# Two transformer blocks in one kernel: x behind the memory panels, late loads of the state-space B matrices, small transposes moved into ffn0

## The chip, the core and the metric

One core of one Trainium2 chip. The metric is the device time of one execution in microseconds (us). In the text PE is TensorE, ACT ScalarE, DVE VectorE, POOL GpSimd and SP SyncE.

## The reference

Two blocks run one after the other on a sequence x of 512 tokens and 1024 channels, in float32. The first block is two layers of feed-forward, attention and feed-forward; the second has a state-space mixer (s5). Cut to what the beginning of the kernel prepares:

```python
def swiglu(x, w_gu, w_down):
    g, u = jnp.split(x @ w_gu, 2, axis=-1)
    return (jax.nn.silu(g) * u) @ w_down
...
# first_block, layer 0
x = layer_norm(DN_ALPHA * x + 0.5 * swiglu(x, ffn_w_gu[layer, 0], ffn_w_down[layer, 0]), ...)
# memory_attention of each layer
k, v = jnp.split(mem @ w_mem_kv, 2, axis=-1)
# s5_direction of the second block: depends on parameters alone up to the recurrence
step = jnp.exp(log_step)[:, None]
lam_bar = jnp.exp(lam * step)
b_bar = ((lam_bar - 1.0) / lam)[..., None] * lax.complex(b_re, b_im)
```

## The kernel before

**Panels.** Nearly all weights are used as panels: 128 output channels by 1024 input channels (512 KB). SP loads panel p into one of four slots of `raw` (`load`, L608); ACT rounds it to the high half (`cast`, L1569, into one of two slots of `wh`), DVE subtracts to get the low half (`rest`, L2097, `wl`), and PE adds high times high, high times low and low times high into one of four PSUM banks (`panel`, L759 and L764; `pair`, L786, does the first two panels of a stage as its input tiles come in one by one). The slot for panel p is loaded once `rest` of panel p - 4 is done. `cast` of panel p waits until PE has finished panel p - 2. Each stage has a number of panels: "mem" has 8 (keys and values of the memory, for both layers), then comes "ffn0" with 68: 16 up-panels, 8 down-panels, 16 up, 8 down, 12 up, 8 down.

**The beginning, by engine.** SP issues IDENT, the memory `MN`, memory panels 0 to 3, then x (`XN`, L658, 2 MB), panels 4 and 5, fifteen small vectors (L662, the first is `ln_g`), panels 6 and 7 and then ffn0's panels. PE transposes the memory (L1148), runs memory panels 0 to 2, and from there on a table, `X_BEHIND`, puts the transposes of the eight tiles of x (`x_t`, L1159, into banks 4 to 7) behind panels 2 to 7. Then it transposes the vectors (`COL`, `POS`: L1168 to L1170), the memory values (`MV` to `VM`: L1180) and the state-space parameters (L1189 to L1193), and starts ffn0. For each tile of x, ACT copies out the high half (`XH`, L1789) and DVE a plain copy and the low half (`XT`, L2406, and `XL`, L2407).

**The state-space parameters.** DVE computes them in a chain of some sixty small steps on 128x48 numbers (`s5_parameters`, L2306 to L2350). Each waits for the one before; in the middle ACT computes two sines. The chain starts once the transposed parameters are there (L2417) and ends in `f_ready`. POOL, which issued the loads of these parameters (L2868 to L2875), waits for `f_ready` and then builds powers, `BB` (L2858 to L2861), `PC`, `PB`, and for each of six tiles (`tile`) the matrices `BK` and `SW`. A tile ends with the copy at L2921, which raises `bk_ready`.

**Fills.** Between parts of ffn0, PE does a fill (`s5_fill`, L1030 and L1037): 16 transposes and 32 small matmuls on what POOL has built for tile t. Fill 0 stands behind the first 16 up-panels, fill 1 behind the down-panels that follow, and so on. POOL's next tile needs the results of the fill before. PE runs its program in order, so a fill whose `bk_ready` is late stops the panels behind it.

```python
def s5_fill(t):                       # PE
    pe.wait_ge(bk_ready, t + 1)
    ...
def x_t(k):                           # PE
    if k == 0: pe.wait_ge(x_in, 16)
```

Of the kernel before, what the change touches and what calls it, by code (L numbers as in the profile page):

```python
# [16 lines left out]
P = 128  # L17
# [125 lines left out]
S5_LOADS = 13  # L143
# [8 lines left out]

X_BEHIND = ((), (), (0,), (1,), (2, 3), (4,), (5,), (6, 7))
# [11 lines left out]
def program(nc, A, C, out, scratch):  # L165

    ctx = ExitStack()
    with ctx:
# [580 lines left out]
        def _(pe):  # L749
# [423 lines left out]
            for layer in range(2):
                for j in range(2):
                    pe.wait_ge(*taken_at("mem", 4 * layer + 2 + j))
                    if layer == 0 and j == 0:
                        pe.wait_ge(tr_done, 1)
                        pe.wait_ge(x_split, 8)
                    for m in range(MT):
                        mm = pe.transpose(ps[:, 4 + 2 * layer + j, m * P:(m + 1) * P], MV[:, 2 * layer + j, m * P:(m + 1) * P], IDENT[:])  # L1180
                    mm.then_inc(tr, 1)
# [6 lines left out]
            for r in range(2):
                pe.transpose(ps[:, 4, r * S5G:(r + 1) * S5G], LAMN[:, r, :], IDENT[0:S5G, 0:S5G])  # L1189
            pe.matmul(ps[:, 4, 2 * S5G:3 * S5G], DSEL, LSN, start=True, stop=True)  # L1190
            pe.transpose(ps[0:S5H, 4, 3 * S5G:4 * S5G], DN, IDENT[0:S5G, 0:S5G]).then_inc(s5_tr, 1)
            for n in range(12):
                mm = pe.transpose(ps[:, 5 + n // 4, (n % 4) * P:(n % 4 + 1) * P], CN[:, n // 6, n % 6].rearrange("p d q -> p (d q)"), IDENT[:])  # L1193
                if n % 4 == 3:
                    mm.then_inc(s5_tr, 1)
# [365 lines left out]
        def _(act):  # L1561
# [16 lines left out]
            def ffn(stage, fill):  # L1578
                off, f0 = 0, 22 * int(stage[3])
                at = 0  # L1580
                for c, nf in enumerate(CHUNKS):
                    for a, b in zip(UP_PARTS[c], UP_PARTS[c][1:]):
                        with act.Fori(a, b) as i:
                            for f in range(2):
# [5 lines left out]
                                cast(p + 3, i)  # L1590
                        fill(at)
# [191 lines left out]
            for layer in range(2):  # L1783
                for j in range(4):
                    k = 4 * layer + j
                    take("mem", k, KM[:, layer, j, :] if j < 2 else MV[:, 2 * layer + j - 2, :], n=M)
                    for e in X_BEHIND[k]:
                        act.wait_ge(tr, 5 + e)
                        act.activation(XH[:, e, :], ps[:, 4 + e % 4, :], ACT.Copy).then_inc(in_hi, 1)  # L1789


            act.wait_ge(tr_done, 1)
            act.activation(CS[:].rearrange("p k e -> p e k"), COL[:, 96 + 101:96 + 117].rearrange("p (e k) -> p e k", e=2), ACT.Silu).then_inc(cs_ready, 1)
            for b, parts in enumerate((((0, 4, 1.0),), ((4, 2, 1.0), (6, 2, -1.0)), ((8, 4, -1.0),))):
                act.wait_ge(s5_tr, 2 + b)
                col = 0
                for r0, n, sign in parts:
                    ins = act.activation(CR[:].rearrange("p r g h -> p (r g h)")[:, r0 * P:(r0 + n) * P], ps[:, 5 + b, col:col + n * P], ACT.Copy, scale=sign)
                    col += n * P
                ins.then_inc(cr_out, 1)  # L1800
# [290 lines left out]
        def _(dve):  # L2091
# [7 lines left out]
            def ffn(stage, fill):  # L2099
                off = 0  # L2100
                at = 0
                for c, nf in enumerate(CHUNKS):
                    for a, b in zip(UP_PARTS[c], UP_PARTS[c][1:]):
                        with dve.Fori(a, b) as i:
                            for f in range(2):
# [1102 lines left out]
```

## Time and profile before

| | |
|---|---|
| median of 3 runs | 2656.57 us (2655.57 to 2660.14) |
| the profiled execution | 2663.71 us |
| its span in the trace | 2661.9 us |
| mean granted clock of TensorE | 0.97 of full |
| PE busy in the span | 2537.7 us (95%) |
| other engines busy | DVE 1448.5, POOL 1047.0, ACT 949.7 us |

The span runs from the first to the last instruction of the core. In a timeline each row has the start and the duration in us, the engine, the line, the operation and the tiles (written <- read). A bracket behind it gives the time that the engine stood idle ahead of it and what ended that. Durations of one matmul overlap those of its neighbours, so the distance of the starts is what counts.

### The profile page before, as it was taken

What the parts mean: (1) busy time and instruction counts of PE and PEld (TensorE: products, weight loads), DVE (VectorE), ACT (ScalarE), POOL (GpSimd) and SP (SyncE); (2) the same over time, 40 slices, a digit from 0 to 9 for tenths busy, and PEclk for the clock granted to TensorE, in tenths of its full rate; (3) what the DMA queues carried; (4) which work ended last, traced back from release to release, by engine and by line L of the source; (5) the groups of instructions that cost most, each with busy time, mean ns of one, the idle gap of its engine ahead of it and who ended that gap; (6) DMA issues with size and microseconds to landing.
All of it is one profiled execution on the core that took longest, in us unless ns stands there. A gap on an engine that the chain in (4) does not pass through costs nothing.

```text
span 2661.9 us, 34283 instructions
## 1 busy us (share of the span) xinstructions
PE 2537.7 (95%) x12622; PEld 2033.8 (76%) x12622; DVE 1448.5 (54%) x2049; ACT 949.7 (36%) x1483; POOL 1047.0 (39%) x698
## 2 busy tenths in 40 slices
PE   6999999898999999999999999889999999988998
PEld 6877887556788887788888777678888877776786
DVE  5545556564755645455554568464333354894453
ACT  3223224454432223332212588453222243353222
POOL 1887884102759943224541412173112054020400
PEclk8999999999999999999999999999999988999999
DMA  7345445311434455244542311245333326333231
GB/s 186 95 113 143 132 125 133 92 31 32 127 107 146 142 146 132 87 130 124 157 123 87 111 46 37 72 109 156 114 103 103 90 93 168 128 130 101 85 91 62
DMA packets 438840, 292.03 MB, mean 110 GB/s; under 512 B 34339, under 2 KB 420186, under 8 KB 435258
## 3 DMA queue, kind: packets, MB, share of 16 engines
q1 hardware_dynamic: 421770, 212.38, 28.3%
q0 software_dynamic: 16944, 77.93, 9.6%
q8 instruction: 83, 1.36, 0.2%
q14 instruction: 43, 0.35, 0.0%
HBM read 272.50 MB, written 20.92 MB: 110 GB/s over the span
## 4 chain that ended last, share of the span: by engine, by line
PE 78%; DVE 7%; POOL 6%; ACT 3%; DMA 2%; issue 2%; SPq 1%; DVEq 0%; ACTq 0%; POOLq 0%
PE ps L759 36%; PE ps L764 18%; PE ps L813 5%; PE ps L786 4%; PE ps L971 2%; PE ps L959 1%; DVE wl L2097 1%; POOL NS L2859 1%; POOL NS L2858 1%; POOL SW L2861 1%; PE ps L1338 1%; PE ps L986 1%; PE ps L1102 1%; DMA raw<-in_ffn_w_gu 1%; ACT wh L1569 1%
## 5 line engine op out<-in xcount | busy, mean ns | idle before, releaser
L2097 DVE TENSOR_TENSOR wl<-raw,wh 128x1024 fp32r<-128x1024 f32 x376 | 625.3, 1664 | 938.3 <-ACT wh L1569 935.2
L1569 ACT ACTIVATE wh<-raw 128x1024 fp32r<-128x1024 f32 x385 | 408.1, 1060 | 1370.6 <-PE ps L764 1177.9
L759 PE MATMUL ps<-XH,wh 128*128 128x512 f32 x1848 | 726.8, 393 | 1.9 <-ACT wh L1569 1.9
L759 PE MATMUL ps<-XL,wh 128*128 128x512 f32 x1848 | 721.3, 390 | 0.0
L764 PE MATMUL ps<-XH,wl 128*128 128x512 f32 x1848 | 457.2, 389 | 0.0
L759 PEld LDWEIGHTS ps<-XH,wh 128*128 128x128 f32 x1848 | 348.4, 189 | 79.2 <-issue 4.2
L759 PEld LDWEIGHTS ps<-XL,wh 128*128 128x128 f32 x1848 | 348.3, 188 | 74.1 <-issue 2.2
L764 PEld LDWEIGHTS ps<-XH,wl 128*128 128x128 f32 x1848 | 346.8, 188 | 72.4 <-issue 0.4
L759 PE MATMUL ps<-HH,wh 128*128 128x512 f32 x528 | 208.2, 394 | 0.0
L759 PE MATMUL ps<-HL,wh 128*128 128x512 f32 x528 | 206.6, 391 | 0.0
L2967 POOL TENSOR_TENSOR NS<-AW,CS 128x2048 f32<-128x2048 f32 x32 | 116.8, 3651 | 216.9 <-PE ps L1050 207.6
L764 PE MATMUL ps<-HH,wl 128*128 128x512 f32 x528 | 134.0, 393 | 0.7 <-DVE wl L2097 0.7
L764 PEld LDWEIGHTS ps<-HH,wl 128*128 128x128 f32 x528 | 98.9, 188 | 23.8 <-DVE wl L2097 1.7
L759 PEld LDWEIGHTS ps<-HL,wh 128*128 128x128 f32 x528 | 99.2, 188 | 22.6 <-issue 1.0
L759 PEld LDWEIGHTS ps<-HH,wh 128*128 128x128 f32 x528 | 99.2, 188 | 22.5 <-issue 1.0
L2821 POOL COPY ACC<-XT 128x512 f32<-128x512 f32 x6 | 3.7, 616 | 263.3 <-DVE XT L2158 263.3
L786 PE MATMUL ps<-XH,wh 128*128 128x512 f32 x188 | 84.2, 448 | 21.9 <-ACT XH L1649 10.3
L2968 POOL TENSOR_TENSOR NS<-NS 128x1024 f32<-128x1024 f32 x32 | 101.6, 3176 | 2.5
L2116 DVE TENSOR_TENSOR HL<-HF,HH 128x512 f32 x88 | 89.7, 1019 | 11.3 <-DVE HF L2114 0.7
L3042 POOL DMA_DIRECT2D BS<-s_b x12 | 6.6, 559 | 221.1 <-PE ps L1102 181.3
L2948 POOL TENSOR_TENSOR XL<-O,XH 128x512 fp32r<-128x512 f32 x16 | 20.6, 1290 | 171.8 <-ACT XH L1775 171.8
L1743 ACT ACTIVATE PR<-PR,NB 128x512 f32<-128x512 f32 (+3 forms) x144 | 79.0, 550 | 20.4 <-DVE NB L2362 19.7
(494 smaller groups left out, 3986.4 us busy)
## 6 DMA issues: line engine op xcount, KB each, us to landing
raw<-in_ffn_w_gu SPq DMA_DIRECT2D x176, 512.0 KB, 3.8
raw<-in_ffn_w_down SPq DMA_DIRECT2D x64, 512.0 KB, 3.6
AW<-in_ada_w POOLq DMA_DIRECT2D x24, 1024.0 KB, 7.6
raw<-in_ffn_w_down SPq DMA_DIRECT2D x32, 384.0 KB, 3.2
BS<-s_b POOLq DMA_DIRECT2D x12, 1024.0 KB, 5.8
raw<-in_odd_w_in SPq DMA_DIRECT2D x24, 512.0 KB, 3.7
raw<-in_even_w_in SPq DMA_DIRECT2D x22, 512.0 KB, 4.4
s_w<-SW POOLq DMA_DIRECT2D x12, 512.0 KB, 6.6
```

Source lines behind the costliest of these rows:

```text
L759: pe.matmul(ps[:, p % 4, 0:n], wh[:, p % 2, k * P:(k + 1) * P], x[:, k, 0:n], start=k == 0 and x is hi, stop=False)
L764: mm = pe.matmul(ps[:, p % 4, 0:n], wl[:, p % 2, k * P:(k + 1) * P], hi[:, k, 0:n], start=False, stop=k == nk - 1)
L786: return pe.matmul(ps[:, (p + e) % 4, 0:n], w[:, (p + e) % 2, c * P:(c + 1) * P], x[:, c, 0:n], start=c == 0 and w is wh and x is hi, stop ...
L813: return pe.matmul(ps[:, (p + e) % 4, :], w[:, (p + e) % 2, k * P:(k + 1) * P], x[:, k, :], start=k == 0 and w is wh and x is HH, stop=k = ...
L959: mm = pe.transpose(ps[:, bank, col:col + P], PR[:, s, POFF[q] + kb * P:POFF[q] + (kb + 1) * P], IDENT[:])
L971: mm = pe.matmul(ps[e * HD:(e + 1) * HD, 7, kb * P:T], vals(kb, e), PT[:, e, at:at + T - kb * P], start=kb == 0, stop=kb == TT - 1)
L1569: act.activation(wh[:, p % 2, :], raw[:, p % 4, :], ACT.Copy).then_inc(w_hi, 1)
L1743: ins = act.activation(PR[:, s, POFF[t]:POFF[t] + (t + 1) * P], PR[:, s, POFF[t]:POFF[t] + (t + 1) * P], ACT.Exp, bias=NB[:, s, t:t + 1], ...
L2097: dve.tensor_tensor(wl[:, p % 2, :], raw[:, p % 4, :], wh[:, p % 2, :].bitcast(F32), ALU.subtract).then_inc(w_lo, 1)
L2116: dve.tensor_tensor(HL[:, k, :], HF[:, f:f + 1, :], HH[:, k, :].bitcast(F32), ALU.subtract).then_inc(h_ready, 1)
L2967: step(pool.tensor_tensor(prod, AW[:, n % 2], CS[:, :, e:e + 1].broadcast_to([P, KD, 2 * P]), ALU.mult))
L2968: step(pool.tensor_tensor(prod[:, 0:4], prod[:, 0:4], prod[:, 4:8], ALU.add))
```

## The change

It touches only the beginning and the first sixteen panels of ffn0.

- SP: x is issued ahead of memory panel 7 and behind the vectors and panel 6, where it was issued ahead of panel 4.
- POOL: the loads of the state-space B matrices (`BN`, four of 192 KB) are issued once the other nine parameter loads and x have landed. The wait for them moves behind the powers, to where `BB` is computed.
- PE: the state-space transposes come behind memory panel 3; all eight `x_t` come behind memory panel 7; the transposes of the vectors come inside ffn0 behind its fourth panel, those of the memory values behind its twelfth; ffn0's first pair waits for `XH` and `XL` apart.
- DVE: `s5_parameters` begins behind the low halves of memory panels 0 to 5. The low halves of the next four panels stand inside it at four set places, and the copies of x ahead of the wait for the sines. `COL`, `POS` and `VM` are copied inside ffn0.
- ACT: it also makes the plain copy of the odd tiles of x, and no longer waits for the vectors ahead of ffn0.

```diff
@@ tables
-S5_LOADS = 13
+S5_LOADS, S5_EARLY = 13, 9
-X_BEHIND = ((), (), (0,), (1,), (2, 3), (4,), (5,), (6, 7))
@@ SP (sync)
             for j in range(8):
-                if j == 4:
+                if j == 7:
                     sp.dma_start(XN[:], A["x"][0].rearrange("(t p) d -> p t d", p=P)).then_inc(x_in, 16)
                 load("mem", j, 0, rows(A["w_mem_kv"][j // 4])[:, :, (j % 4) * P:(j % 4 + 1) * P])
                 if j == 5:
...
@@ PE, split_at and ffn
+                if stage == "ffn0":
+                    return lambda k: ((in_hi, 5 + k), all_of(k))
...
                             for j in (2, 3):
                                 panel(stage, j, 0, XH, XL)
+                                if no == 0 and j == 3:
+                                    columns_t()
                             a = 1
+                            if no == 0:
+                                with pe.Fori(1, 3) as i:
+                                    for j in range(4):
+                                        panel(stage, off + j, i, XH, XL)
+                                values_t()
+                                a = 3
@@ PE, s5_fill
                 pe.wait_ge(bk_ready, t + 1)
+                if t == 0:
+                    pe.wait_ge(vm_ready, 4)
@@ PE, x_t and the beginning
-                if k < 4:
-                    pe.wait_ge(mem_split, k + 1)
-                else:
+                if k >= 4:
                     pe.wait_ge(x_split, k - 3)
...
+            pe.wait_ge(setup, 2)
             for k in range(KD):
                 panel("mem", k, 0, MH, ML, n=M, need=(lambda c: (mem_split, c // 2 + 1)) if k == 0 else None)
-                for e in X_BEHIND[k]:
-                    x_t(e)
-            pe.wait_ge(col_in, 16 * COL_LOADS)
-            pe.wait_ge(x_split, 5)
...
-            pe.wait_ge(s5_in, 16 * S5_LOADS)
-            pe.wait_ge(vm_ready, 4)
...
+                if k == 3:
+                    s5_transposes()
+            for k in range(KD):
+                if k == 0:
+                    pe.wait_ge(s5_dve, 1)
+                elif k < 4:
+                    pe.wait_ge(cr_out, k)
+                x_t(k)
             ffn("ffn0", s5_fill)
@@ ACT and DVE, ffn: the loop of the first four f pairs of ffn0
+                    cuts = (0, 2, 3, 4) if c == 0 and stage == "ffn0" else UP_PARTS[c]
+                    for a, b in zip(cuts, cuts[1:]):
...
+                        if len(cuts) == 4 and b < 4:
+                            (columns if a == 0 else values)()
+                            continue
@@ ACT, the beginning (the copies to CR now stand after layer 0's panels)
+            for e in range(KD):
+                act.wait_ge(tr, 5 + e)
+                if e % 2:
+                    act.activation(XT[:, e, :], ps[:, 4 + e % 4, :], ACT.Copy)
+                act.activation(XH[:, e, :], ps[:, 4 + e % 4, :], ACT.Copy).then_inc(in_hi, 1)
@@ DVE, the beginning
-            def s5_parameters():
+            S5_PAUSES = (11, 21, 31, 41)
+            def s5_parameters(behind_rest, behind_angles):
...
+                    if n[0] in S5_PAUSES:
+                        behind_rest()
...
+                behind_angles()
                 dve.wait_ge(sin_out, 1)
...
+            for k in range(4):
                 rest(BASE["mem"] + k + 2)
...
+            def x_out():
+                while rested[0] < KD:
+                    mem_rest()
+                for e in range(KD):
+                    dve.wait_ge(in_hi, 5 + e)
+                    if e % 2 == 0:
+                        dve.tensor_copy(XT[:, e, :], ps[:, 4 + e % 4, :])
+                    dve.tensor_tensor(XL[:, e, :], ps[:, 4 + e % 4, :], XH[:, e, :].bitcast(F32), ALU.subtract).then_inc(x_split, 1)
+            s5_parameters(mem_rest, x_out)
@@ POOL
                     pool.dma_start(CN[:, r, :, e, :], ...
+            pool.wait_ge(s5_in, 16 * S5_EARLY)
+            pool.wait_ge(x_in, 16)
+            for r, bn in enumerate(("s5_b_re_2", "s5_b_im_2")):
+                for e in range(2):
                     pool.dma_start(BN[e * S5P:(e + 1) * S5P, r], ...
-            pool.wait_ge(s5_in, 16 * S5_LOADS)
...
+            pool.wait_ge(s5_in, 16 * S5_LOADS)
             product([FB5[:, r, :].rearrange("p (g o) -> p g o", o=1)...
```

On SP, from the start of the program, before:

```order
L608 DMA raw<-in_w_mem_kv 128x8x128 x4
L658 DMA XN<-in_x 128x4x1024
L608 DMA raw<-in_w_mem_kv 128x8x128 x2
L662 DMA CN<-in_ln_g 48x128
...
L662 DMA CN<-in_c_ctx 8x128
L608 DMA raw<-in_w_mem_kv 128x8x128 x2
```

and now:

```order
L606 DMA raw<-in_w_mem_kv 128x8x128 x6
L660 DMA CN<-in_ln_g 48x128
...
L660 DMA CN<-in_c_ctx 8x128
L606 DMA raw<-in_w_mem_kv 128x8x128
L656 DMA XN<-in_x 128x4x1024
L606 DMA raw<-in_w_mem_kv 128x8x128
```

Fifteen vector loads and three memory panels moved from behind x to ahead of it; one memory panel and all of ffn0 stay behind it.

On DVE, the end of the beginning before (`wl` is the low half of a panel, `TS` the scratch tile of the parameter chain):

```order
L2407 TENSOR_TENSOR XL<-ps,XH 128x512
L2409 COPY COL<-ps 128x213
L2410 COPY POS<-ps 128x64
L2413 COPY VM<-ps 128x2x128 x4
L2417 COPY PS<-ps 128x144
```

and now, from the start of the chain, from its last pause, and from its last step ahead of the sines (the L2453 rows are two each time, since ACT makes the copy of the odd tiles):

```order
L2120 TENSOR_TENSOR wl<-raw,wh 128x1024 x5
L2437 COPY PS<-ps 128x144
...
L2120 TENSOR_TENSOR wl<-raw,wh 128x1024
L2362 SCALAR_TENSOR_TENSOR TS<-TS 128x48
L2363 TENSOR_SCALAR TS<-TS 128x48
L2452 COPY XT<-ps 128x512
L2453 TENSOR_TENSOR XL<-ps,XH 128x512 x2
```

The chain's first part moved from behind the copies of x to ahead of them, and `COL`, `POS` and `VM` are gone from here.

On ACT, at the head of ffn0 (`wh` is the high half of a panel, `SG` the silu of a gate), before:

```order
L1802 ACTIVATE TS<-TS 128x48
L1803 ACTIVATE TS<-TS 128x48
L1583 UNCONDITIONAL_BRANCH
L1583 ISA
L1568 ISA
L1569 ACTIVATE wh<-raw 128x1024
```

and now:

```order
L1821 ACT_TABLE_LOAD
L1821 ACTIVATE TS<-TS 128x48
L1822 ACTIVATE TS<-TS 128x48
L1598 UNCONDITIONAL_BRANCH
L1598 ISA
L1582 ISA
L1583 ACT_TABLE_LOAD
L1583 ACTIVATE wh<-raw 128x1024
L1603 ISA
L1604 ACT_TABLE_LOAD
L1604 ACTIVATE SG<-ps 128x512
```

Before, one table load stood at L1793, ahead of the first silu; now there is one ahead of the sines and two inside the loop over the first two pairs of f.

## Rows read from the trace of the kernel before

**Rows 1.** Timeline of PE, 28 to 158 us (columns as told above).

```profile
28.41 1.12 PE L1159 MATMUL ps<-IDENT,XN 128*128 128x128 f32 x4 [8.29 <-DMA XN<-in_x]
...
33.89 0.60 PE L1159 MATMUL ps<-IDENT,XN 128*128 128x128 f32 x4
...
47.40 1.03 PE L1159 MATMUL ps<-IDENT,XN 128*128 128x128 f32 x8
...
53.34 1.64 PE L1180 MATMUL ps<-IDENT,MV 128*128 128x128 f32 x8 [4.52 <-DVE POS L2410]
...
59.17 0.77 PE L786 MATMUL ps<-XH,wh 128*128 128x512 f32 x1
...
145.13 1.97 PE L764 MATMUL ps<-XH,wl 128*128 128x512 f32 x8
151.50 3.68 PE L1030 MATMUL ps<-IDENT,BK 128*128 128x128 f32 x16 [4.39 <-POOL SW L2921]
...
157.30 0.50 PE L813 MATMUL ps<-HH,wh 128*128 128x512 f32 x1
```

**Rows 2.** Timeline of POOL, 72 to 152 us.

```profile
72.22 1.20 POOL L2858 TENSOR_TENSOR NS<-NS 128x48 f32<-128x48 f32 x1 [40.04 <-DVE FB L2350]
...
84.73 1.50 POOL L2858 TENSOR_TENSOR NS<-FB,SW 128x768 f32<-128x768 f32 x1
...
150.04 1.40 POOL L2921 COPY SW<-CR 128x128 f32<-128x128 f32 x2
```

**Rows 3.** Timeline of DVE, 34 to 68 us.

```profile
34.03 1.23 DVE L2097 TENSOR_TENSOR wl<-raw,wh 128x1024 fp32r<-128x1024 f32 x1 [14.32 <-ACT wh L1569]
35.17 0.68 DVE L2406 COPY XT<-ps 128x512 f32<-128x512 f32 x1
...
67.53 0.21 DVE L2335 SCALAR_TENSOR_TENSOR TS<-TS 128x48 f32<-128x48 f32 x1 [0.44 <-ACT TS L1803]
```

**Rows 4.** Timeline of SP's DMA issues, 1 to 36 us.

```profile
1.69 6.38 SPq L608 DMA_DIRECT2D raw<-in_w_mem_kv  x4
8.12 1.74 SPq L658 DMA_DIRECT2D XN<-in_x  x1
...
14.08 15.87 SPq L662 DMA_DIRECT2D CN<-in_ln_g  x1
...
35.74 0.30 SPq L662 DMA_DIRECT2D CN<-in_c_ctx  x1
```

**Rows 5.** DMA issues of 0 to 60 us: KB each, median us to landing.

```profile
raw<-in_ffn_w_gu SPq DMA_DIRECT2D x6, 512.0 KB, 4.5
XN<-in_x SPq DMA_DIRECT2D x1, 2048.0 KB, 20.3
MN<-in_mem SPq DMA_DIRECT2D x1, 1024.0 KB, 5.2
```

**Rows 6.** The same, the issue at 11.34 us.

```profile
raw<-in_w_mem_kv SPq DMA_DIRECT2D x1, 512.0 KB, 21.6
```

**Rows 7.** The same, the first load of a C matrix.

```profile
SW<-in_s_c_re POOLq DMA_DIRECT2D x1, 192.0 KB, 6.8
```

**Rows 8.** By stretch: length, busy PE, PEld, DVE, ACT, POOL; then PEclk, DMA, GB/s.

```profile
20.00:28.00 8.00, 0.12 (x2) 0.00 (x0) 0.00 (x0) 0.00 (x0) 0.00 (x0) 0.68 1.05 206
...
38.00:45.00 7.00, 7.00 (x62) 7.00 (x61) 4.77 (x8) 4.62 (x8) 0.00 (x0) 1.00 1.17 300
...
151.50:157.30 5.80, 5.80 (x49) 4.19 (x49) 2.83 (x5) 1.19 (x2) 0.30 (x1) 0.61 0.31 90
201.40:205.10 3.70, 3.70 (x50) 2.62 (x49) 2.45 (x4) 2.14 (x3) 0.29 (x1) 1.00 0.09 26
```

**Rows 9.** Timeline of ACT, 15 to 34 us.

```profile
15.53 0.37 ACT L1576 ACTIVATE KM<-ps 128x256 f32<-128x256 f32 x1
...
18.35 0.37 ACT L1576 ACTIVATE KM<-ps 128x256 f32<-128x256 f32 x1
32.93 1.06 ACT L1569 ACTIVATE wh<-raw 128x1024 fp32r<-128x1024 f32 x1 [14.21 <-DMA raw<-in_w_mem_kv]
```

More of the change, by code:

```diff
@@ L1160, in x_t, with s5_transposes @@
                 mm.then_inc(tr, 1)
+            def s5_transposes():
+                pe.wait_ge(s5_in, 16 * S5_EARLY)
+                for r in range(2):
+                    pe.transpose(ps[:, 4, r * S5G:(r + 1) * S5G], LAMN[:, r, :], IDENT[0:S5G, 0:S5G])
+                pe.matmul(ps[:, 4, 2 * S5G:3 * S5G], DSEL, LSN, start=True, stop=True)
+                pe.transpose(ps[0:S5H, 4, 3 * S5G:4 * S5G], DN, IDENT[0:S5G, 0:S5G]).then_inc(s5_tr, 1)
+                for n in range(12):
+                    mm = pe.transpose(ps[:, 5 + n // 4, (n % 4) * P:(n % 4 + 1) * P], CN[:, n // 6, n % 6].rearrange("p d q -> p (d q)"), IDENT[:])
+                    if n % 4 == 3:
+                        mm.then_inc(s5_tr, 1)
@@ new lines, in columns_t, with values_t @@
+            def columns_t():
+                pe.wait_ge(col_in, 16 * COL_LOADS)
+                pe.wait_ge(x_split, 8)
+                pe.transpose(ps[:, 4, 0:96], CN1[:], IDENT[0:96, 0:96])
+                pe.transpose(ps[:, 4, 96:96 + 117], CN2[:], IDENT[0:117, 0:117])
+                pe.transpose(ps[:, 4, 256:256 + 64], PN[:].rearrange("a b c -> a (b c)"), IDENT[0:64, 0:64]).then_inc(tr, 1)
+            def values_t():
+                pe.wait_ge(tr_done, 1)
+                for n in range(4):
+                    pe.wait_ge(*taken_at("mem", 4 * (n // 2) + 2 + n % 2))
+                    for m in range(MT):
+                        mm = pe.transpose(ps[:, 4 + n, m * P:(m + 1) * P], MV[:, n, m * P:(m + 1) * P], IDENT[:])
+                    mm.then_inc(tr, 1)
@@ L1173, in _ @@
[L1173 to L1181, printed above, removed]
@@ L1184, in _ @@
-            pe.wait_ge(setup, 2)
-            pe.wait_ge(s5_in, 16 * S5_LOADS)
-            pe.wait_ge(vm_ready, 4)
[L1188 to L1195, printed above, removed]
+                if k == 3:
+                    s5_transposes()
@@ L1590, in ffn @@
                                 cast(p + 3, i)
+                        if len(cuts) == 4 and b < 4:
+                            if a == 0:
+                                conditions()
+                            continue
                         fill(at)
@@ L1786, in _ @@
                     take("mem", k, KM[:, layer, j, :] if j < 2 else MV[:, 2 * layer + j - 2, :], n=M)
[L1787 to L1800, printed above, removed]
+                if layer == 0:
+                    for b, parts in enumerate((((0, 4, 1.0),), ((4, 2, 1.0), (6, 2, -1.0)), ((8, 4, -1.0),))):
+                        act.wait_ge(s5_tr, 2 + b)
+                        col = 0
+                        for r0, n, sign in parts:
+                            ins = act.activation(CR[:].rearrange("p r g h -> p (r g h)")[:, r0 * P:(r0 + n) * P], ps[:, 5 + b, col:col + n * P], ACT.Copy, scale=sign)
+                            col += n * P
+                        ins.then_inc(cr_out, 1)
+            for e in range(KD):
[3 more added lines that the diff above has]
+                act.activation(XH[:, e, :], ps[:, 4 + e % 4, :], ACT.Copy).then_inc(in_hi, 1)
             act.wait_ge(sin_in, 1)
@@ L1803, in _, with conditions @@
             act.activation(TS5[:, 1, :], TS5[:, 2, :], ACT.Sin, scale=0.5).then_inc(sin_out, 1)
+            def conditions():
+                act.wait_ge(tr_done, 1)
+                act.activation(CS[:].rearrange("p k e -> p e k"), COL[:, 96 + 101:96 + 117].rearrange("p (e k) -> p e k", e=2), ACT.Silu).then_inc(cs_ready, 1)
             ffn("ffn0", s5_fill)
@@ L2102, in ffn @@
                 for c, nf in enumerate(CHUNKS):
-                    for a, b in zip(UP_PARTS[c], UP_PARTS[c][1:]):
+                    cuts = (0, 2, 3, 4) if c == 0 and stage == "ffn0" else UP_PARTS[c]
+                    for a, b in zip(cuts, cuts[1:]):
                         with dve.Fori(a, b) as i:
@@ L2419, in _, with mem_rest, columns, values @@
             dve.wait_ge(s5_dve, 1)
-            s5_parameters()
+            rested = [4]
+            def mem_rest():
+                rest(BASE["mem"] + rested[0] + 2)
+                rested[0] += 1
+            def x_out():
[7 more added lines that the diff above has]
+            s5_parameters(mem_rest, x_out)
+            def columns():
+                dve.wait_ge(tr, 13)
+                dve.tensor_copy(COL[:], ps[:, 4, 0:213])
+                dve.tensor_copy(POS[:].rearrange("p j l -> p (j l)"), ps[:, 4, 256:320]).then_inc(tr_done, 1)
+            def values():
+                for n in range(4):
+                    dve.wait_ge(tr, 14 + n)
+                    dve.tensor_copy(VM[:, n // 2, :, (n % 2) * P:(n % 2 + 1) * P], ps[:, 4 + n, 0:MT * P].rearrange("p (m c) -> p m c", m=MT)
+                                    ).then_inc(vm_ready, 1)
             ffn("ffn0", s5_fill)
```

18 lines of the change are left out of this document (2 added, 16 removed).

## Prediction

> **What bounds the kernel now.** I read four views in this order. First the timeline of PE at the beginning [rows 1]: PE stands idle 8.29 us for x at 28.41, idles again 4.52 us ahead of 53.34 for the columns that DVE copies out, starts ffn0 at 59.17, and stops once more ahead of fill 0 at 151.50, 4.39 us for POOL's copy at L2921. From 59.17 to the end of the last up-panel at 147.10 it never waits. Second POOL [rows 2]: it sits 40.04 us until DVE's parameter chain ends, starts at 72.22 and works without a gap to 151.44, which releases fill 0. So two chains meet there: PE's, from 59.17, and POOL's, from 72.22. PE would have arrived 4.4 us earlier; POOL's chain ends last. Behind fill 0 the two advance together, since POOL's next tile waits for that fill. What the change gains is therefore the shift of the first down-panel behind fill 0, at 157.30 [rows 1], and that is where I do the sum. Third, DVE [rows 3]: its chain stands behind all copies of x. Fourth, SP and the DMA views [rows 4 to 8]: x is issued at 8.12 and lands 20.3 us later; what is issued behind it lands late too: panel 4, issued at 11.34, takes 21.6 us, and the issue of `ln_g` at 14.08 holds SP's queue for 15.87 us, until 1.5 us behind the landing of x (8.12 + 20.3 = 28.4).
>
> A difference of 0.2% (5.3 us) is about what a measurement of this kernel can tell from none.
>
> **When x lands now.** Memory panels 4 and 5 are still issued at about 11.3 and 13.7, `ln_g` at 14.08, but x is not ahead of them. How long `ln_g` then blocks is between 0.64 us, what an unblocked load like it took, and 15.87 us [rows 4]. The first four panels took 6.38 us to issue with up to three large loads in flight, so a block of a few microseconds is the nearest case: I take 3, which gives 17.7. The other fourteen vectors took 6.1 us (29.95 to 36.04) [rows 4]: 23.8. Panel 6 takes 0.4, so x is issued at 24.2. A load of 1 MB took 5.2 us [rows 5], and each further MB 3.5 us at the 300 GB/s of 38 to 45 us [rows 8]: 8.7 us, plus 1.3 us for what panel 6 still has to move. **x lands at 34.2**, 5.8 us later than before; without any block at 31.8.
>
> **When ffn0 starts.** Meanwhile PE is not held by x: panels 3 to 6 run, at 2.82 us each (the distance of two `KM` copies [rows 9]), from 20.1 (28.41 - 8.29) to about 34 with 2 us of state-space transposes between them. The C matrices these need took 6.8 us to land [rows 7], and are issued back to back now, the last near 12.3; even with some queueing they are there by 22.9. Two paths run behind x. Panel 7 lands 1.7 us later (512 KB at 300 GB/s), 35.9; its high half takes 1.06 us [rows 9], the panel 2.82: 39.8. The other: by the pattern of `ln_g`, the third large load behind x (ffn0's panel 1) is issued only 1.6 us after x lands, 35.8, and takes 4.5 us [rows 5]: 40.3. DVE must make its low half before it copies x, behind its high half: 1.06 + 1.23 [rows 9, 3] makes 42.6. The second path ends last. Then PE's transposes of x tiles 4 to 7 each wait for DVE to be done with tiles 0 to 3. DVE now has three operations for two tiles, at 0.6 us (the distance of the starts [rows 3]): 6 x 0.6 = 3.6 us, 46.2. The last transposes take 0.5, and eight hand-overs some 0.3 together: **ffn0 starts at 47.0**, 12.2 us earlier than at 59.17. ACT's half, twelve copies at about 0.5 us, lies beside DVE's.
>
> **To fill 0 on PE.** The sixteen up-panels took 147.10 - 59.17 = 87.9 us. The transposes of the vectors and values are added inside: the vectors ended PE's row at 47.40 to 48.8, so half a microsecond, and eight value transposes like the eight of 47.40 take 0.9 us at full clock [rows 1]. PE arrives at 47.0 + 87.9 + 1.4 = 136.3. The 4.52 us wait for DVE's columns is gone: their release is needed eight panels later. DVE's copies of columns and values (2.2 us) and ACT's silu stand inside a loop in which both idle over 40%, and so do the three table loads that ACT gets (one ahead of the sines, two in the loop, run twice each): I cost them at nothing. If that cover failed each would cost PE about a microsecond.
>
> **To fill 0 on POOL.** DVE's last four tiles of x take 3.6 us more, 49.8, then from the sines to POOL's start 72.22 - 67.53 = 4.7 us [rows 2, 3] and 0.3 for ACT's table: 54.8. POOL's chain took 151.44 - 72.22 = 79.2: 134.0. That is 2.3 us ahead of PE, so the wait at fill 0 goes, and PE itself is what is late next. The B matrices are needed 12.5 us into the chain (84.73 - 72.22), at 67.3; issued from 34.4 on, they should land by 55.
>
> **Fill 0.** It ran from 151.50 to 157.30, 5.80 us at a granted clock of 0.61, partly at 1.2 GHz, after the idle stretch. Fill 1, at full clock and without a wait ahead, took 3.7 (the stretch from 201.40 to 205.10) [rows 8]. With no stop ahead of it fill 0 should look like fill 1: 136.3 + 3.7 = 140.0 in the place of 157.3. **The gain is 17.3 us.** Everything behind is moved as a whole.
>
> **The sum.** The profiled execution itself took 2663.71 us, 7.1 above the median of 2656.57; its beginning holds nothing that explains this, so I subtract from the median: 2656.6 - 17.3 = 2639.3 (2646.4 for an execution like the profiled one).
>
> **The rivals.**
> 1. *The B matrices slow the panels behind x.* They consist of runs of 64 bytes. For it: while they and x were in flight, at 20 to 28 us, the rate was 206 GB/s against 300 at 38 to 45 [rows 8]. If that holds for the three 512 KB panels behind x, they take 7.6 us in the place of 5.2, and the time is 2641.7. Against it: the first C matrix took 6.8 us to land [rows 7], so matrices issued at 34.4 should move their bulk when those panels are in. The Trainium skill, "DMA: Bandwidth & Descriptors", Specifications, says that transfers need at least 512 bytes for full rate and smaller ones turn into read-modify-write; by that rule this rival is the rule of the new order, and the rate at 20 to 28 us agrees with it.
> 2. *POOL stays the bound at fill 0.* Its lead is 2.3 us on a chain of 79.2. DVE works beside it in other places now; were POOL 5% slower (4 us) PE would wait 1.7 us and fill 0 would again run partly at half clock, 2.1 us: 2643.1.
> 3. *SP's queue blocks as before.* If `ln_g` holds the queue to 29.95 again, for another reason than x, x is issued at 36.4, lands at 46.4, and ffn0 starts at 59.2: only the stop at POOL and the slow fill are saved, 5.1 us, or 3.2 if panel 7 runs at half clock behind the idle stretch, as the panel between the rows at 28.41 and 33.89 did [rows 1], 1.9 us more. 2651.5 to 2653.4. Against it: the block ended right when x was in.
> 4. *Slower.* The same block, and x again takes 20.3 us, from 36.4 to 56.7. Panel 7 then ends at 64.2 (1.7 + 1.06 + 4.7 at half clock), ffn0 starts 6.7 us later, 70.9, and the first down-panel stands at 163.9, 6.6 us later than now: 2663.2. It decides once x lands behind about 50. Against it: no C or B load is in flight with x then.
> 5. *The gain is given back later.* Fills 2 and 3 stand near POOL's limit, but their distance to the fill ahead does not change, so I see no mechanism.
>
> **Numbers.** Forecast 0.66; rival 1 0.11, rival 2 0.10, rival 3 0.07, rival 4 0.03, rival 5 or something unseen 0.03. The forecast's own range is 2635 (no block of `ln_g`: 2.4 us, and panel 1 of ffn0 not held, 0.5; MB of x at the faster rate of its 4 KB rows) to 2642 (blocks of 6 us). Rivals 1 and 2 with a longer block reach to 2647. The range is 2633 to 2647. Faster by over 0.2% is the forecast with rivals 1 and 2 and a part of the rest: 0.90; rival 3 lies within 0.2%: 0.06; slower 0.04.
>
> **What would show it.** In the changed kernel's trace: x issued at 20 to 27 and landed at 31 to 37; the issue of `ln_g` short; PE idle between panels 6 and 7 of "mem" instead of between 2 and 3; the first matmul of `pair` of ffn0 at 44 to 49; no wait for POS or VM; POOL's first product at 52 to 57 and no wait at BB; fill 0 at 134 to 139, without a wait and at full clock, 3.6 us long; fills 1 to 3 at the same distances as now. Wrong it would be if fill 0 waited for POOL, if x landed behind 40, or if the C matrices held PE ahead of panel 4.

## The result and the profile after

| | kernel before | changed kernel |
|---|---|---|
| median of 7 runs each | 2663.53 us (2655.57 to 2670.19) | 2645.72 us (2641.14 to 2657.33) |
| ratio, 95% interval | | 0.9951 [0.9932, 0.9969] |
| profiled execution: time, span, clock | 2663.71, 2661.9, 0.970 | 2641.14, 2639.2, 0.975 |
| ffn0 starts on PE | 59.17 | 46.93 |
| POOL's first product | 72.22 | 54.81 |
| fill 0 on PE | 151.50, after a wait of 4.39 | 136.24, no wait |
| first down-panel | 157.30 | 139.84 |

The change makes the kernel faster by 0.49% (0.31% to 0.68%): of 2663.5 that is 13.1 us, between 8.3 and 18.1. The two medians differ by more, 17.8, since three of the seven runs of the changed kernel lie at 2653 to 2657. The forecast was 17.3, and in the traces the first down-panel stands 17.46 earlier. The absolute time, 2645.7, is 6.4 above the 2639.3 forecast, near the upper end of the range.

The timeline of PE in the changed kernel (start, length, engine, line, operation, idle time before it), to set beside [rows 1]:

```profile
22.83 0.32 PE L1174 MATMUL ps<-IDENT,SW 48*128 48x48 f32 x2
...
36.25 1.91 PE L1167 MATMUL ps<-IDENT,XN 128*128 128x128 f32 x16
43.52 3.76 PE L1167 MATMUL ps<-IDENT,XN 128*128 128x128 f32 x16 [5.35 <-DVE XL L2453]
46.93 0.78 PE L784 MATMUL ps<-XH,wh 128*128 128x512 f32 x1
...
136.24 1.91 PE L1040 MATMUL ps<-IDENT,BK 128*128 128x128 f32 x16
138.09 1.81 PE L1047 MATMUL ps<-SW,BB 128*16 128x240 f32 x32
139.84 0.50 PE L811 MATMUL ps<-HH,wh 128*128 128x512 f32 x1
```

The three stops of [rows 1], 8.29 for x, 4.52 for the columns and 4.39 for POOL, are gone. One new stop of 5.35 us stands between the two halves of x's transposes. PE comes to the first half straight from memory panel 7, without a wait for x or for a panel. Fill 0 takes 3.6 us (139.84 - 136.24) in the place of 5.80.

SP's issues, to set beside [rows 4], and how long the loads took (KB each, median us to landing), beside [rows 5]:

```profile
1.69 12.30 SPq L606 DMA_DIRECT2D raw<-in_w_mem_kv  x6
14.03 0.71 SPq L660 DMA_DIRECT2D CN<-in_ln_g  x1
...
20.66 0.40 SPq L606 DMA_DIRECT2D raw<-in_w_mem_kv  x1
21.12 0.57 SPq L656 DMA_DIRECT2D XN<-in_x  x1
```

```profile
XN<-in_x SPq DMA_DIRECT2D x1, 2048.0 KB, 8.7
...
SW<-in_s_c_re POOLq DMA_DIRECT2D x2, 192.0 KB, 4.6
...
SW<-in_s_b_im POOLq DMA_DIRECT2D x2, 192.0 KB, 11.9
```

`ln_g` holds the queue for 0.71 us in the place of 15.87, with two panels just ahead of it. x is issued at 21.12 and has landed at 29.8 (21.12 + 8.7): the same 2 MB took 20.3 us before.

The timeline of DVE, where the new stop comes from (L2120: low half of a panel; L2363: an operation of the parameter chain; L2452 and L2453: copies of x):

```profile
25.66 0.19 DVE L2337 TENSOR_SCALAR TS<-PS 128x48 f32<-128x48 f32 x1
...
29.20 1.23 DVE L2120 TENSOR_TENSOR wl<-raw,wh 128x1024 fp32r<-128x1024 f32 x1 [1.22 <-ACT wh L1583]
...
40.70 1.23 DVE L2120 TENSOR_TENSOR wl<-raw,wh 128x1024 fp32r<-128x1024 f32 x1
41.84 0.20 DVE L2362 SCALAR_TENSOR_TENSOR TS<-TS 128x48 f32<-128x48 f32 x1
42.08 0.19 DVE L2363 TENSOR_SCALAR TS<-TS 128x48 f32<-128x48 f32 x1
42.18 0.68 DVE L2452 COPY XT<-ps 128x512 f32<-128x512 f32 x1
```

From 25.66 to 42.27 DVE works through the chain with four low halves among it, nearly without a gap (1.22 us before the first, none before the last). These are the low halves of memory panels 6 and 7 and of ffn0's panels 0 and 1. ACT had the high half of ffn0's panel 1 done at 37.57 and that of x's first tile at 38.33:

```profile
36.51 1.06 ACT L1583 ACTIVATE wh<-raw 128x1024 fp32r<-128x1024 f32 x1 [1.50 <-PE ps L762]
...
37.74 0.59 ACT L1818 ACTIVATE XH<-ps 128x512 fp32r<-128x512 f32 x1
```

DVE comes to x's tiles only at 42.18, 3.9 us behind the second of these, when the chain has reached its last step ahead of the sines. Ahead of the first, ACT waited for PE and not for the load: no load held DVE there.

And POOL, beside [rows 2]:

```profile
54.81 0.26 POOL L2903 TENSOR_TENSOR NS<-NS 128x48 f32<-128x48 f32 x1 [18.75 <-DVE FB L2382]
...
131.64 1.89 POOL L2970 COPY SW<-CR 128x128 f32<-128x128 f32 x2
```

It is done at 133.53, 2.7 us ahead of PE.

### The profile page after: what moved, and what is told of

It is laid out like the page before. It is cut to its first block, busy times and chain, and to the rows that moved or that the text cites. A ratio compares the mean times of both kernels' runs of the same rounds, so it can differ in the third digit from the quotient of the medians.

```text
span 2639.2 us, 34272 instructions
## 1 busy us (share of the span) xinstructions
PE 2527.0 (96%) x12622; PEld 2024.1 (77%) x12622; DVE 1438.8 (55%) x2045; ACT 958.3 (36%) x1491; POOL 1046.8 (40%) x698
## 4 chain that ended last, share of the span: by engine, by line
PE 82%; DVE 7%; ACT 4%; POOL 3%; DMA 2%; issue 2%; DVEq 0%; SPq 0%; ACTq 0%; POOLq 0%
PE ps L757 38%; PE ps L762 19%; PE ps L811 5%; PE ps L784 4%; PE ps L979 2%; PE ps L967 1%; DVE wl L2120 1%; PE ps L1352 1%; PE ps L994 1%; DMA raw<-in_ffn_w_gu 1%; PE ps L1112 1%; POOL SW L2906 1%; ACT wh L1583 1%; PE ps L1146 1%; PE ps L986 1%
## 5 line engine op out<-in xcount | busy, mean ns | idle before, releaser
L2120 DVE TENSOR_TENSOR wl<-raw,wh 128x1024 fp32r<-128x1024 f32 x376 | 618.0, 1644 | 932.9 <-ACT wh L1583 929.7
L757 PEld LDWEIGHTS ps<-HL,wh 128*128 128x128 f32 x528 | 99.2, 188 | 22.5 <-issue 1.0
L2140 DVE TENSOR_TENSOR HL<-HF,HH 128x512 f32 (+1 forms) x88 | 89.2, 1014 | 10.5
L1762 ACT ACTIVATE PR<-PR,NB 128x512 f32<-128x512 f32 (+3 forms) x144 | 79.2, 553 | 21.6 <-DVE NB L2394 21.0
```

Source lines behind the costliest of these rows:

```text
L757: pe.matmul(ps[:, p % 4, 0:n], wh[:, p % 2, k * P:(k + 1) * P], x[:, k, 0:n], start=k == 0 and x is hi, stop=False)
L1762: ins = act.activation(PR[:, s, POFF[t]:POFF[t] + (t + 1) * P], PR[:, s, POFF[t]:POFF[t] + (t + 1) * P], ACT.Exp, bias=NB[:, s, t:t + 1], ...
L2120: dve.tensor_tensor(wl[:, p % 2, :], raw[:, p % 4, :], wh[:, p % 2, :].bitcast(F32), ALU.subtract).then_inc(w_lo, 1)
```

## The experiments

All are variants of the changed kernel, but for two of the kernel before. "First down-panel" is the mark that the forecast's sum was made for.

| kernel | x landed | ffn0 | POOL starts | wait at fill 0 | first down-panel | time, us (runs) |
|---|---|---|---|---|---|---|
| changed | 29.8 | 46.93 | 54.81 | 0 | 139.84 | 2645.72 (7) |
| the same again | | 47.21 | 54.99 | 0 | 139.50 | 2643.53 (6) |
| B loads early | 37.0 | 53.23 | 61.12 | 0 | 145.64 | 2644.67 (1) |
| x ahead of panel 4 | 21.1 | 55.61 | 63.50 | 0 | 148.51 | 2651.14 (1) |
| small transposes ahead | | 52.81 | 58.22 | 0 | 144.31 | 2640.27 (1) |
| DVE's chain behind x | | 43.71 | 61.10 | 0.91 | 144.09 | 2636.81 (1) |
| copies of x one pause sooner | | 45.59 | 55.91 | 0.93 | 139.00 | 2645.54 (6) |
| and POOL's copies for L8 later | | 44.41 | 54.76 | 0 | 136.71 | 2639.15 (6) |
| POOL 7.5 us longer | | 48.93 | 56.82 | 3.93 | 147.44 | 2646.40 (1) |
| before, B loads late | 21.4 | 57.47 | 70.53 | 3.96 | 156.02 | 2660.47 (12) |
| before, again | 28.0 | 58.95 | 72.04 | 3.67 | 157.74 | 2674.70 (1) |

Single times do not rank these kernels (the last section has their scatter); their marks at the beginning do, down to about 2 us. The kernel with POOL 7.5 us longer differs from the changed one only behind POOL's first products, and yet its ffn0 started 2.0 us later, since PE came to x's transposes 2.1 us later in this execution.

**The changed kernel again**, beside 17 runs of the kernel before.

> The changed kernel again, to size the gain. Theory A (two chains meet at fill 0 and everything behind only moves along): the first down-panel stands at 139.8 us in every profile of it, 17.5 us ahead of 157.3, and the times differ by 17 +- 4 us, a ratio near 0.9935. Rival N (part of the gain is given back later in the kernel): the first down-panel is at 139.8 again, but the ratio is nearer 0.995 to 0.997, and the distance from 139.8 to the end is longer than the 2504.6 us from 157.3 to the end of the kernel before.

Measured: 2643.53 us against 2661.20, ratio 0.9941 [0.9920, 0.9961], a gain of 15.7 us (10.4 to 21.3). The marks come back within 0.4 us. From the first down-panel to the end it is 2499.4 and 2497.4 us in the two traces of the changed kernel, against 2504.6 in the kernel before: no sign that a part of the gain is given back.

**Only the B loads late**, in the kernel before. The diff, of POOL's loads; the wait for all loads moves down to the product that reads B, and PE's transposes wait for the nine others alone:

```diff
-                    pool.dma_start(BN[...], A[bn]...).then_inc(s5_in, 16)
-            pool.wait_ge(s5_in, 16 * S5_LOADS)
+            pool.wait_ge(s5_in, 16 * 9)
+            pool.wait_ge(x_in, 16)
+            for r, bn in enumerate(("s5_b_re_2", "s5_b_im_2")):
+                for e in range(2):
+                    pool.dma_start(BN[...], A[bn]...).then_inc(s5_in, 16)
```

> The kernel before with one part of the change alone: the B loads wait for x, x stays ahead of panel 4. Theory D (the B loads, runs of 64 bytes, made x late): x, issued at 8.1, lands at 17 to 20 us instead of 28.4, the 8.3 us wait of PE for x shrinks to under 1, ln_g blocks for 4 to 6 us only, ffn0 starts at 48 to 52, POOL starts 8 to 10 us sooner than at 72.2 and the first down-panel stands at 147 to 149: 8 to 10 us of the 17.5, a ratio near 0.9965. Rival Q (x was late because of the volume in its own queue, panels 1 to 3 ahead of it): x lands at 25 or later, and the gain is under 4 us.

Measured: ratio 0.9995 [0.9980, 1.0010]: nothing. In its trace x takes 13.0 us in the place of 20.3 and lands at 21.4, and the block of `ln_g` ends with it again (14.49 + 6.92 = 21.41). PE's wait for x is gone. The timeline of PE shows where the seven microseconds went:

```profile
21.94 0.60 PE L1159 MATMUL ps<-IDENT,XN 128*128 128x128 f32 x4
...
37.26 0.58 PE L759 MATMUL ps<-MH,wh 128*128 128x256 f32 x1 [4.47 <-ACT wh L1569]
...
51.34 1.94 PE L1180 MATMUL ps<-IDENT,MV 128*128 128x128 f32 x8 [4.06 <-DVE POS L2410]
...
149.77 3.67 PE L1030 MATMUL ps<-IDENT,BK 128*128 128x128 f32 x16 [3.96 <-POOL SW L2925]
```

A panel issued at 28.58, behind all the vectors, is late now and travels with the B loads, which are issued from 22.02 on; PE's waits for DVE's columns and for POOL are there as before. 1.3 us are left at the first down-panel. Each expectation missed in part: x landed between the 17 to 20 of theory D and the 25 of rival Q, and the gain is under 4 us, as rival Q had it, where theory D had 8 to 10. An x that comes sooner is worth little here as long as the panels stand behind it in the queue.

**The B loads early**, in the changed kernel; the waits of PE and POOL on these semaphores are fitted to it, all else is as there:

```diff
...
                     pool.dma_start(CN[...], A[cn]...).then_inc(s5_in, 16)
-            pool.wait_ge(s5_in, 16 * S5_EARLY)
-            pool.wait_ge(x_in, 16)
-            for r, bn in enumerate(("s5_b_re_2", "s5_b_im_2")):
-                for e in range(2):
-                    pool.dma_start(BN[...], A[bn]...).then_inc(s5_in, 16)
+                    pool.dma_start(BN[...], A[bn]...).then_inc(w1_in, 16)
```

> The changed kernel with the B loads back among the C loads, counted apart so that PE does not wait for them. Theory A' (DVE's chain, which held the copies of x until 42.2 us, sets the start of ffn0, and x has slack): x, issued at 21, lands within 1 us of 30.3, since the B runs are in by about 22, ffn0 starts at 46.9 +- 1 and the first down-panel stands at 139.8 +- 1. Rival D' (the B loads still get in the way, of panels 4 and 5 or of x): panel 4 or x come 3 us or more later, ffn0 starts at 49 or later.

Measured, from its issues and their landing:

```profile
24.84 2.77 SPq L656 DMA_DIRECT2D XN<-in_x  x1
```

```profile
XN<-in_x SPq DMA_DIRECT2D x1, 2048.0 KB, 12.2
...
SW<-in_s_c_im POOLq DMA_DIRECT2D x2, 192.0 KB, 8.7
```

x is issued 3.7 us later (the issues of the vectors ahead of it are slower), takes 12.2 us in the place of 8.7 (its own issue alone 2.77 in the place of 0.57), panel 7 holds PE for 3.58 us, and the first down-panel comes 5.8 us later. So this part of the change is worth some 6 us once the other parts are made; rival D' was right, and theory A', which had B in by about 22 (the last landed at 27.8) and x within 1 us of 30.3 (37.0), was wrong. B's 768 KB in runs of 64 bytes cost more than their size: at the 300 GB/s of [rows 8] they would be 2.6 us, and x landed 7.2 us later. By the Trainium skill, "DMA: Bandwidth & Descriptors", Specifications, transfers under 512 bytes are read-modify-write and fall short of full rate; the 7.2 us for 2.6 us of bytes agree with it.

**x ahead of panel 4**, in the changed kernel: `if j == 7` becomes

```diff
-                if j == 7:
+                if j == 4:
                     sp.dma_start(XN
```

> The changed kernel with the load of x back ahead of panel 4; all else as changed. Theory A': x lands at 16 to 19 us; ln_g blocks for 3 to 5 us, panels 6 and 7 come at 28 to 32; DVE's chain stays the bound or is held 1 to 3 us by the later panels, ffn0 starts at 47 to 50, so the place of x is worth 0 to 3 us. Rival P (the place of x behind the panels is what the change lives on, as its name says): panels 4 and 5 land behind 23, PE stands idle ahead of panel 4, and ffn0 starts at 51 or later.

Measured, SP's issues and ACT's cast of panel 6:

```profile
7.97 1.74 SPq L656 DMA_DIRECT2D XN<-in_x  x1
...
13.95 7.08 SPq L660 DMA_DIRECT2D CN<-in_ln_g  x1
...
27.55 3.50 SPq L606 DMA_DIRECT2D raw<-in_w_mem_kv  x2
```

```profile
37.75 1.06 ACT L1583 ACTIVATE wh<-raw 128x1024 fp32r<-128x1024 f32 x1 [7.36 <-DMA raw<-in_w_mem_kv]
```

`ln_g` stands behind x again, until x is in (7.97 + 13.1 = 21.1; 13.95 + 7.08 = 21.0); panels 6 and 7 are issued at 27.55 and PE waits 7.11 us for the first. ffn0 starts at 55.61, against the 47 to 50 of theory A' and the 51 or later of rival P, though PE waits ahead of panel 6 (7.11 us) and hardly ahead of panel 4 (0.45). First down-panel +8.7: this is the largest single difference. It doesn't work through x's own landing, which is 8.7 us earlier here, but through what x keeps behind it. It is not x's place alone, though: POOL issues the B loads once x is in, so an earlier x sends them off from 21.65 on, and panels 6 and 7, issued at 27.55, travel beside them (the first took 10.2 us to land, against 3.9 in the changed kernel). How the 8.7 us divide between the queue and B is not shown.

**The small transposes ahead of ffn0**, in the changed kernel:

```diff
-                                if no == 0 and j == 3:
-                                    columns_t()
...
-                                values_t()
...
+            columns_t()
+            values_t()
             ffn("ffn0", s5_fill)
```

DVE's copies of them stand right behind those of x.

> The changed kernel with the small transposes (vectors, memory values) ahead of ffn0 again, their copies on DVE right behind x. Theory A: PE waits for DVE's last tile of x and its copy of the vectors, about 4 us, so ffn0 starts at 50 to 52; POOL starts 2.5 to 3.5 us later, at 57 to 58.5; PE has 1.4 us less to do inside, and the first down-panel stands at 142 to 144, 2 to 4 us later. Rival: they are free where they were, since ffn0's first products wait for the same tiles of x: the first down-panel within 1 us of 139.8.

Measured: PE waits 2.31 us for DVE ahead of the columns and 0.60 ahead of the values; ffn0 starts 5.9 us later, POOL 3.4; fill 0 does not wait, and the first down-panel comes 4.5 us later, a little beyond the 2 to 4 expected. They are not free ahead of ffn0.

**DVE's chain behind the copies of x**, in the changed kernel:

```diff
-            s5_parameters(mem_rest, x_out)
+            x_out()
+            s5_parameters(lambda: None, lambda: None)
```

> The changed kernel with DVE's parameter chain behind the copies of x, as in the kernel before; its load and transposes stay early. Theory A (two chains): DVE is free for x at 38 to 39 us instead of 42.2, so ffn0 starts at 43 to 44, 3 to 4 us sooner, but POOL starts at 61 to 63 instead of 54.8, becomes the bound again, fill 0 waits 7 to 10 us and runs partly at half clock, and the first down-panel stands at 146 to 148. Rival S (PE's chain alone counts, POOL follows it anyway): the first down-panel moves with the start of ffn0, to 136 to 137.

Measured: ffn0 starts 3.2 us earlier, POOL 6.3 later, and POOL is the last at fill 0, though by 0.91 us and not by the 7 to 10 expected:

```profile
140.45 1.97 PE L1040 MATMUL ps<-IDENT,BK 128*128 128x128 f32 x16 [0.91 <-POOL SW L2971]
142.35 1.81 PE L1047 MATMUL ps<-SW,BB 128*16 128x240 f32 x32
144.09 0.50 PE L811 MATMUL ps<-HH,wh 128*128 128x512 f32 x1
```

The first down-panel comes 4.25 us later although PE's stop shrank from 5.35 to 1.92. That settles who holds the copies of x: the chain. It also shows that the chain may not simply go behind them. A new wait of 3.68 us at 58.79 came with it: ACT's cast of a panel stands behind the sines, for which DVE's chain is late. The granted clock is 0.50 from there to 62.00 and 0.66 to 66.00, which costs some 3 us more. So PE itself is ready for fill 0 only at 139.5, 6.5 us later than its earlier start promised, and both chains are about 4 us late here.

**The copies of x one pause sooner**: the chain stops three times for a low half and then lets the copies go ahead of its last part.

```diff
-            S5_PAUSES = (11, 21, 31, 41)
+            S5_PAUSES = (11, 21, 31)
...
                         behind_rest()
+                    if n[0] == S5_PAUSES[-1]:
+                        behind_angles()
...
-                behind_angles()
                 dve.wait_ge(sin_out, 1)
```

> The changed kernel with DVE's copies of x at the third pause of the chain (behind step 31) instead of behind its last step ahead of the sines; the low half of the last panel ahead of them. Theory A': the copies of x start at 39.5 instead of 42.2, ffn0 starts at 44.3 +- 0.6, PE could be at fill 0 at 133.5; DVE's total work is the same, but the sines and ACT's table load are not hidden any more, so POOL starts at 56 to 57 and is done at 134.8 to 135.8: fill 0 waits 1 to 2 us, and the first down-panel stands at 138.5 to 140, within 1.5 us of 139.8. Rival L (loads set the start of ffn0, as the prediction had it): ffn0 starts at 46.9 +- 0.5 as now.

Measured: PE's stop 2.33 us in the place of 5.35, ffn0 1.3 us earlier in spite of an x issued 1.25 us later, POOL 1.1 us later. Fill 0 waits 0.93 us for POOL: first down-panel 139.00. Ratio to before 0.9941 [0.9920, 0.9962], not to be told from the changed kernel's.

**And POOL's copies for L8 later.** POOL's four small copies L2944 to L2946 move from its chain to the place where it waits for fill 0.

```diff
-            for r in range(2):
-                step(pool.tensor_copy(L8[:, 0, r, :], PW[:, 0, L, :]))
...
                 ins.then_inc(bk_ready, 1)
+                if t == 0:
+                    for r in range(2):
+                        step(pool.tensor_copy(L8[:, 0, r, :], PW[:, 0, L, :]))
...
```

> The kernel with the copies of x at DVE's third pause, and POOL's four copies for L8 (1.7 us in [rows 2]'s chain) made while it waits for fill 0. Theory (POOL's chain is by 0.9 us the later of the two at fill 0 there): the wait of 0.93 us ahead of fill 0 goes, first down-panel at 138.1 in the place of 139.0, against 139.84 in the changed kernel; of the whole nothing that can be measured (1.7 us is 0.06%), ratio to before 0.993 to 0.995. Rival: PE's own path is the same 0.9 us late, and the first down-panel stays at 139.0.

Measured:

```profile
133.11 1.91 PE L1040 MATMUL ps<-IDENT,BK 128*128 128x128 f32 x16
134.97 1.81 PE L1047 MATMUL ps<-SW,BB 128*16 128x240 f32 x32
136.71 0.50 PE L811 MATMUL ps<-HH,wh 128*128 128x512 f32 x1
```

No wait; first down-panel 3.1 us ahead of the changed kernel's, more than the 1.7 expected, since ffn0 started at 44.41 here. Of the 2.3 us that it gained on the version before, 1.2 are this earlier start and 0.9 the wait; POOL released fill 0 at 131.57, 1.5 us ahead of PE, so with its 1.7 us of copies still in the chain it would have come about level with PE. Ratio to before 0.9909 [0.9885, 0.9933], the best of all versions and below the 0.993 to 0.995 expected; the interval overlaps that of the changed kernel, so the step from the one to the other is shown by the trace, not by the times.

**POOL 7.5 us longer**, in the changed kernel: SW is cleared three times.

```diff
-            step(pool.memset(SW[:], 0.0))
+            for again in range(3):
+                step(pool.memset(SW[:], 0.0))
```

> The changed kernel with POOL's clearing of SW done three times in the place of once, 2 x 3.75 = 7.5 us more on its chain. Theory (rival 2's mechanism and its price): POOL releases fill 0 at 141.0, PE, which arrives at 136.2, waits 4.8 us, fill 0 then runs partly at half clock and takes 5.8 us as in the kernel before: first down-panel at 146.8, 7.0 later. Rival (the clock does not fall in so short a wait, as with the waits of 0.9 us of the two kernels that moved DVE's work): 3.6 us for the fill, first down-panel at 144.6.

Measured, the timeline of PE and the stretch by windows (length, busy time of PE, PEld, DVE, ACT, POOL; PEclk, DMA share, GB/s):

```profile
142.18 3.58 PE L1040 MATMUL ps<-IDENT,BK 128*128 128x128 f32 x16 [3.93 <-POOL SW L2971]
145.69 1.81 PE L1047 MATMUL ps<-SW,BB 128*16 128x240 f32 x32
147.44 0.50 PE L811 MATMUL ps<-HH,wh 128*128 128x512 f32 x1
```

```profile
142.18:147.44 5.26, 5.26 (x49) 4.11 (x49) 2.83 (x5) 1.20 (x2) 0.31 (x1) 0.68 0.35 103
```

POOL releases fill 0 1.2 us later than expected, since it started at 56.82, 2 us later than in the changed kernel. Behind a wait of 3.93 us the fill takes 5.26 us at a granted clock of 0.68, in the place of 3.6 at full clock; behind 0.91 us it took 3.64 at full clock. The slow fill is thus a price of the wait itself: 1.7 us here, 2.2 behind the 4.39 us of [rows 1], none behind 0.91 or 0.93.

**The kernel before again**, unchanged.

> The kernel before, unchanged, for a second trace of it. Theory A (the beginning is the same in every execution; what scatters by some 8 us between executions lies behind the first down-panel): x issued within 0.5 us of 8.12, first down-panel within 1 us of 157.30, and the rest of the span anything from 2490 to 2505 us. Rival B (the beginning scatters too, through the loads): the first down-panel off by 2 us or more, and the forecast's gain of 17.3 us would hang on the execution that was read.

Measured: x issued at 8.20, 19.8 us to its landing, first down-panel at 157.74 against 157.30: the beginning repeats within half a microsecond. The rest did not keep to the 2490 to 2505 us expected: it took 2515.2. The whole took 2674.70 us, 11 more than the first profiled execution, and at one place, 1100 us in, this execution loses 11.7 us. First the kernel before as [rows 1] had it, then again:

```profile
1108.20 7.25 PE L1313 MATMUL ps<-ZB,AW 128*128 128x62 f32 x64
1115.30 7.31 PE L1313 MATMUL ps<-ZB,W 128*128 128x62 f32 x64
```

```profile
1104.34 0.66 PE L1305 MATMUL ps<-IDENT,VT 128*128 128x128 f32 x4 [1.25 <-ACT VT L1576]
1104.83 12.53 PE L1313 MATMUL ps<-ZB,AW 128*128 128x62 f32 x64
1117.16 13.86 PE L1313 MATMUL ps<-ZB,W 128*128 128x62 f32 x64
```

```profile
1107.00:1114.00 7.00, 7.00 (x35) 7.00 (x34) 0.00 (x0) 0.00 (x0) 0.00 (x0) 0.50 0.20 59
1114.00:1121.00 7.00, 7.00 (x35) 7.00 (x34) 0.00 (x0) 1.80 (x3) 0.00 (x0) 0.50 0.00 0
1121.00:1128.00 7.00, 7.00 (x34) 7.00 (x35) 0.00 (x0) 0.00 (x0) 0.00 (x0) 0.50 0.00 0
```

The same 128 matmuls took 14.2 us and 26.0 us (starts of the panel behind: 1122.42 and 1130.78). PE is busy throughout and waits for nobody; the granted clock is 0.50, which is 1.2 GHz, where the first execution shows 1.00. The other ten traces, of the changed kernel and its variants and of the kernel with B late, have these matmuls at the pace of the first execution, 275 ns each; the slow ones take 421.

## Why the prediction came out as it did

**The mechanism** was right in the main: two chains meet at fill 0, PE's stops for x, for the columns and for POOL went, PE took the 89.3 us of the sum from ffn0's start to fill 0, fill 0 ran without a wait at full clock (3.7 us in the sum, 3.6 measured), and what follows moved along as a whole. Fill 4 starts 188.41 us behind the first down-panel in both kernels, and the 128 matmuls told of above 950.9 us behind it before and 950.4 now. First down-panel: forecast 140.0, measured 139.84 and 139.50. That close a hit is partly luck, as the next two points show, and two of the signs named did not come: x landed at 29.8 and not at 31 to 37, and PE did not stand idle between memory panels 6 and 7.

**"How long `ln_g` then blocks … I take 3"** was mis-sized: 0.71. The block goes with x, not with the panels just ahead: where x stood ahead of `ln_g`, it ended within 0.1 us of x's landing (the kernel with B late, the one with x ahead of panel 4) or 1.5 to 1.7 us behind it (the kernel before, twice), however long that took. The row of an unblocked load in [rows 4] was the right one to take, not the middle. x was issued at 21.12 and not at 24.2, and it took 8.7 us with no 1.3 us of backlog, so it landed at 29.8, not 34.2.

**"DVE must make its low half before it copies x"**: this step failed. The prediction bounded the copies of x by the load of ffn0's panel 1, landing at 40.3, and counted DVE's parameter chain nowhere ahead of them. That low half does stand ahead of the copies, at 40.70, but its load did not set the time: issued at 26.8, it landed at about 35, and its high half was done at 37.57. What held DVE until 42.27 was the chain. So neither x, 4.4 us earlier than forecast, nor the earlier panel brought the copies forward, and by luck the two errors cancelled: copies at 42.6 forecast, 42.18 measured; ffn0 at 47.0 forecast, 46.93 measured. The experiments with the chain behind the copies and with the copies a pause sooner show the cause: PE's stop fell to 1.92 and 2.33 us, with loads no sooner.

**POOL** started at 54.8 as forecast and needed 78.7 us for 79.2. Its lead over PE was 2.7 us for 2.3.

**The sum's base** failed: "so I subtract from the median". The median of three runs, 2656.57, lay low among the runs of this kernel; seven had 2663.53, seventeen others 2661.20. That is the 6.4 us between 2639.3 and 2645.7: the base lay 7.0 low and the medians differ by 17.8 for 17.3. The prediction's other figure, 2646.4, came close because the profiled execution happened to lie at the middle of the seven: the profiled execution of the changed kernel took 2641.14. The gain itself was forecast at 17.3; measured ratios make it 13.1 (8.3 to 18.1) and 15.7 (10.4 to 21.3), both intervals holding the forecast. Whether the true gain is the 17.46 us of the trace or some microseconds less, these runs do not settle.

**The rivals.** 1, B slows the panels: it does (beside B, from 30.32 on, ffn0's panels took up to 12.8 us to land, where the slowest of 0 to 60 us took 7.0 before), but no panel held PE in this order. 2, POOL as the bound: two versions that sped PE up or put POOL back reached it at once, so the margin of 2.7 us was real and thin. Its price of 2.1 us at half clock, behind a wait of 1.7, was not met as such: it was 1.7 us behind a wait of 3.93 and nothing behind 0.9. 3 and 4 needed `ln_g` to block without x; it doesn't. 5: nothing was seen.

**What each part is worth**, given the others: x's place 8.7 us (with B's effect in it), B's place 5.8, the small transposes' place 4.5, the place of DVE's chain 4.25. They do not add up, 23.3 beside the 17.5 of all: the parts hang on one another. Alone, B's place is worth 1.3 at the mark and nothing that the times tell. Each figure is from a single trace, good to about 2 us.

## What to carry to other kernels

When a load comes sooner, ask for every engine that copies it out what stands ahead of the copy in that engine's own order; a chain that seems to lie beside other work is no cover for what is queued behind it. A change of several moves has to be priced with all moves made: one alone gave 1.3 us here and was worth 5.8 among the others. And subtract a forecast gain from the median of many runs; one of three lay 4.6 to 7.0 us low here.

## What the runs showed of the hardware

Executions of the kernel before differ by up to 22 us (2652.42 to 2674.70), and the clock goes with it: the 7 runs of the changed kernel have spans from 2639.2 (mean granted clock 0.975) to 2655.4 (0.970), and the product of span and clock stays within 2571 and 2576. The two traces of the kernel before show one such place, 128 matmuls of 62 columns at 0.50 in one and at 1.00 in the other, with the same idle stretch (1.25 and 1.26 us) ahead of them. The Trainium skill, "TensorE: Matmul & The Clock Gate", Part 1, ties the lower level to an idle engine. This trace does not agree: PE was busy throughout those 26 us. What made the clock fall in one of the twelve traces is open, and it wasn't tried.

The second surprise is how much the time of a 2 MB load depends on its company: 8.7 us beside three panels issued within 1.6 us of it (390 GB/s in all, 22.5 to 28.5 us), 12.2 behind B's short runs, the last of which was still in flight for 3 us, 13.0 and 13.1 with the C matrices and two panels, 20.3 with B and C and two panels (206 GB/s, 20 to 28 us [rows 8]).
